# Bias residuals on VectorE, a later shift-row wait, eviction by bank and block experts by one product in a mixer and experts kernel

**Profile.** How to read it: one execution, slowest core, us unless ns; L and a number is a source line. 1 busy time by engine, 2 the same in 40 slices (tenths; PEclk the granted TensorE clock), 3 DMA queues, 4 the chain that set the end, 5 groups by cost and what they waited for, 6 DMA issues and landing times.

```text
span 1575.1 us, 22197 instructions
## 1 busy us (share of the span) xinstructions
PE 1493.6 (95%) x6777; PEld 1172.9 (74%) x6778; DVE 1395.5 (89%) x1176; ACT 1024.7 (65%) x837; POOL 228.5 (15%) x132
## 2 busy tenths in 40 slices
PE   1899999689999999999999999999999999999997
PEld 1455577568888888888888888888888888888874
DVE  4397787689999999999999999999999999999996
ACT  1112664257777777777777777777777777777763
POOL 1010613000111111111111111111111111111110
PEclk9898979789999999999999999999999999999999
DMA  9962432587999995899999999999999996798973
GB/s 331 416 222 81 146 140 92 191 326 304 383 371 373 378 373 201 336 357 377 377 377 364 373 377 383 384 357 377 381 380 379 367 382 253 295 376 346 377 261 120
DMA packets 80628, 499.46 MB, mean 317 GB/s; under 512 B 11475, under 2 KB 12215, under 8 KB 27261
## 3 DMA queue, kind: packets, MB, share of 16 engines
q1 hardware_dynamic: 48908, 324.85, 50.7%
q10 hardware_dynamic: 19008, 138.42, 21.9%
q0 software_dynamic: 12688, 35.89, 9.4%
HBM read 482.85 MB, written 27.54 MB: 324 GB/s over the span
## 4 chain that ended last, share of the span: by engine, by line
PE 82%; DVE 3%; ACT 1%; issue 0%; DMA 0%; DVEq 0%; ACTq 0%; POOLq 0%
PE ps L1586 31%; PE ps L1612 24%; PE ps L1589 16%; PE ps L1580 2%; PE ps L1569 2%; PE ps L1562 2%; PE ps L1437 2%; DVE arena L1056 0%; PE ps L1660 0%; PE ps L1656 0%; DVE rows L1063 0%; PE ps L1457 0%; PE ps L1652 0%; DVE w_ring L1140 0%; PE ps L1471 0%
## 5 line engine op out<-in xcount | busy, mean ns | idle before, releaser
L717 ACT ACTIVATE w_ring<-w_slots 128x2048 fp32r<-128x2048 f32 x272 | 518.1, 1917 | 229.8 <-PE ps L1589 139.8
L1140 DVE TENSOR_TENSOR w_ring<-w_slots,w_ring 128x2048 fp32r<-128x2048 f32 x272 | 616.8, 2288 | 29.5 <-ACT w_ring L717 25.4
L1586 PE MATMUL ps<-w_ring,xT 128*128 128x512 f32 x2176 | 556.2, 398 | 0.0
L1586 PEld LDWEIGHTS ps<-w_ring,xT 128*128 128x128 f32 x2176 | 406.3, 189 | 85.5 <-issue 0.6
L1612 PE MATMUL ps<-w_ring,aT 128*128 128x512 f32 x1632 | 379.0, 391 | 0.0
L1612 PEld LDWEIGHTS ps<-w_ring,aT 128*128 128x128 f32 x1632 | 303.9, 188 | 61.6
L1146 DVE TENSOR_TENSOR w_ring<-w_slots,w_ring 128x2048 fp32r<-128x2048 f32 x136 | 308.2, 2287 | 24.7 <-ACT w_ring L721 24.7
L1589 PE MATMUL ps<-w_ring,xT 128*128 128x512 f32 x1088 | 292.9, 391 | 0.7 <-DVE w_ring L1140 0.7
L721 ACT ACTIVATE w_ring<-w_slots 128x2048 fp32r<-128x2048 f32 x136 | 257.4, 1925 | 53.7 <-PE ps L1589 53.7
L1589 PEld LDWEIGHTS ps<-w_ring,xT 128*128 128x128 f32 x1088 | 205.2, 189 | 45.1 <-DVE w_ring L1140 1.1
L494 POOL DMA_INDIRECT ys_scratch<-arena,cur_out x33 | 89.7, 2717 | 829.6 <-ACT arena L712 753.7
(11 more groups left out here) (270 smaller groups left out, 1106.0 us busy)
## 6 DMA issues: line engine op xcount, KB each, us to landing
w_slots<-in_exp_w SPq DMA_DIRECT2D x260, 1024.0 KB, 11.6
w_slots<-in_exp_w ACTq DMA_DIRECT2D x132, 1024.0 KB, 6.9
w_slots<-in_w_mod SPq DMA_DIRECT2D x16, 1024.0 KB, 18.7
w_slots<-in_w_in SPq DMA_DIRECT2D x8, 1024.0 KB, 20.8
w_slots<-in_w_mod SPq DMA_DIRECT2D x16, 512.0 KB, 5.2
w_slots<-in_w_out SPq DMA_DIRECT2D x4, 1024.0 KB, 5.0
ys_scratch<-arena POOLq DMA_DIRECT2D x5, 512.0 KB, 7.4
arena<-in_x SPq DMA_DIRECT2D x1, 2048.0 KB, 15.0
```

The costliest lines, as they stand in the source:

```text
L717: nc.scalar.activation(w_ring[:, (k + off) % NRING, HI, :], w1_slots[:, k, :], ACT.Copy).then_inc(h_w1, 1)
L1140: V.tensor_tensor(w_ring[:, r, LO, :], w1_slots[:, k, :], w_ring[:, r, HI, :].bitcast(F32), ALU.subtract).then_inc(d_w1, 1)
L1586: T.matmul(ps[:, n, :], xT[:, x, k, :], w_ring[:, r, HI, 512 * n:512 * n + 512], start=False, stop=False)
```

**Old kernel.**

| what | value |
|---|---|
| time, median of three runs | 1575.81 us |
| profiled execution, its own time | 1576.91 us |
| profiled execution, span of the core | 1575.1 us |
| mean granted TensorE clock | 0.971 of full speed |
| PE busy | 1493.6 us (95%) |
| DVE busy | 1395.5 us (89%) |
| ACT busy | 1024.7 us (65%) |
| POOL busy | 228.5 us (15%) |
| chain that ended last, share of PE | 82% |

**Computes.**

```python
x = x + gate1[:, None, :] * (mixed @ w_out[l])
h = _modulate(_rmsnorm(x, norm2_g[l]), shift2, scale2)
x = x + gate2[:, None, :] * moe_ffn(h, router_w[l], ...)   # h * (1 + scale2) + shift2 goes in

def moe_ffn(h, ...):          # assignments sorted by expert, in blocks of 128 rows
    logits = hf @ router_w + router_b
    top_vals, top_idx = lax.top_k(logits, TOP_K)
    ...
    padded = ((sizes + EXPERT_BLOCK - 1) // EXPERT_BLOCK) * EXPERT_BLOCK
    pad_end = jnp.cumsum(padded)
    block_expert = jnp.minimum(
        jnp.searchsorted(pad_end, jnp.arange(n_blk) * EXPERT_BLOCK, side='right'), N_EXPERTS - 1)
    # per block: hh = xb @ w1[e] + b1[e]; clamped SwiGLU; act @ w2[e] + b2[e]
```

**Change tried.** The bias subtractions go from GpSimd to VectorE, placed where VectorE waits for a projection, and ScalarE's roundings of the biases move in its order accordingly. The wait for the shift row goes behind the scaling by the scale row. The turned `h2` is evicted and signalled one PSUM bank (four of eight column tiles) at a time. The block experts are counted with one expert block per partition and spread to all partitions by one TensorE product with the identity; the tables' signal comes behind that. The last tile's `h2` store is issued by GpSimd and not by SyncE, and the `x1` stores wait for `x1` itself.

```diff
 # SyncE
-                sp.wait_ge(s["v_h2"], t + 1)
-                sp.dma_start(h2_d[part(t), :], rows[:, t, :]).then_inc(st_h2, 16)
+                if t < NT - 1:
+                    sp.wait_ge(s["v_h2"], t + 1)
+                    sp.dma_start(h2_d[part(t), :], rows[:, t, :]).then_inc(st_h2, 16)
+                sp.wait_ge(s["v_x1"], t + 1)
                 sp.dma_start(x1_d[part(t), :], x1[:, t, :]).then_inc(st_x1, 16)
 # GpSimd
-            pool.wait_ge(s["g_bf"], 1)
-            nc.gpsimd.tensor_tensor(b_f32[0:96, :], b_f32[0:96, :], b_bf, ALU.subtract).then_inc(s["g_bf"], 1)
-            pool.wait_ge(s["g_bf"], 4)
-            nc.gpsimd.tensor_tensor(b_f32[64:96, :], b_f32[64:96, :], b_bf[64:96, :], ALU.subtract).then_inc(s["g_bf"], 1)
...
-            pool.wait_ge(st_h2, 16 * NT)
+            pool.wait_ge(s["v_h2"], NT)
+            pool.dma_start(h2_d[part(NT - 1), :], rows[:, NT - 1, :]).then_inc(st_h2last, 16)
+            pool.wait_ge(st_h2, 16 * (NT - 1))
+            pool.wait_ge(st_h2last, 16)
             pool.wait_ge(s["v_tables"], 1)
 # ScalarE
             def h2T_evac(t):
-                act.wait_ge(s["t_h2T"], t + 1)
-                nc.scalar.activation(colsT[:, :, part(t)], ps[:, 6:8, :].rearrange("p b (c q) -> p (b c) q", c=4),
-                                     ACT.Copy).then_inc(s["a_h2T"], 1)
-            act.wait_ge(l_be, 96)
-            act.wait_ge(s["m_mod"], 2)
-            nc.scalar.activation(b_f32[0:96, DFF:2 * DFF], b_f32[0:96, DFF:2 * DFF], ACT.Identity,
-                                 bias=cst[0:96, C_ONES:C_ONES + 1]).then_inc(b_one, 1)
-            act.wait_ge(b_one, 1)
-            nc.scalar.activation(b_bf, b_f32[0:96, :], ACT.Copy).then_inc(s["g_bf"], 1)
+                for j in range(2):
+                    act.wait_ge(s["t_h2T"], 2 * t + j + 1)
+                    nc.scalar.activation(colsT[:, 4 * j:4 * j + 4, part(t)], ps[:, 6 + j, :].rearrange("p (c q) -> p c q", c=4),
+                                         ACT.Copy).then_inc(s["a_h2T"], 1)
             for t in range(NT):
-                if t == 1:
-                    act.wait_ge(s["g_bf"], 2)
-                    nc.scalar.activation(b_bf[32:64, :], b_f32[32:64, :], ACT.Copy).then_inc(s["g_bf"], 1)
-                    nc.scalar.activation(b_bf[64:96, :], b_f32[64:96, :], ACT.Copy).then_inc(s["g_bf"], 1)
-                if t == 2:
+                if t == NT - 1:
                     act.wait_ge(s["g_bf"], 5)
                     nc.scalar.activation(b_bf[64:96, :], b_f32[64:96, :], ACT.Copy).then_inc(s["g_bf"], 1)
-                if t == NT - 1:
                     h2T_evac(t - 1)
...
+                if t == 0:
+                    act.wait_ge(l_be, 96)
+                    act.wait_ge(s["m_mod"], 2)
+                    nc.scalar.activation(b_f32[0:96, DFF:2 * DFF], b_f32[0:96, DFF:2 * DFF], ACT.Identity,
+                                         bias=cst[0:96, C_ONES:C_ONES + 1]).then_inc(b_one, 1)
+                    act.wait_ge(b_one, 1)
+                    nc.scalar.activation(b_bf, b_f32[0:96, :], ACT.Copy).then_inc(s["g_bf"], 1)
+                if t == 2:
+                    act.wait_ge(s["g_bf"], 2)
+                    nc.scalar.activation(b_bf[64:96, :], b_f32[64:96, :], ACT.Copy).then_inc(s["g_bf"], 1)
                 if 1 <= t < NT - 1:
                     h2T_evac(t - 1)
+                if t == 2:
+                    nc.scalar.activation(b_bf[32:64, :], b_f32[32:64, :], ACT.Copy).then_inc(s["g_bf"], 1)
 # VectorE
                     route(0)
+                    dve.wait_ge(s["g_bf"], 4)
+                    V.tensor_tensor(b_f32[64:96, :], b_f32[64:96, :], b_bf[64:96, :], ALU.subtract).then_inc(s["g_bf"], 1)
                 if t + 1 < NT:
                     mixT_evac(t + 1)
+                if t == 2:
+                    dve.wait_ge(s["g_bf"], 1)
+                    V.tensor_tensor(b_f32[0:96, :], b_f32[0:96, :], b_bf, ALU.subtract).then_inc(s["g_bf"], 1)
                 dve.wait_ge(s["m_out"], 2 * t + 2)
...
                 if t == 0:
-                    dve.wait_ge(s["a_rows2"], 2)
+                    dve.wait_ge(s["a_rows2"], 1)
                 h2 = rows[:, t, :]
                 link(V.scalar_tensor_tensor(h2, x1[:, t, :], st[:, 132 + t:133 + t], gs2_row, ALU.mult, ALU.mult))
+                if t == 0:
+                    dve.wait_ge(s["a_rows2"], 2)
                 V.tensor_tensor(h2, h2, sh2_row, ALU.add).then_inc(s["v_h2"], 1)
...
-            block_experts(0, FIRST_BLKS)
+            link(V.tensor_scalar(cmp_be, bend, cst[:, C_P:C_P + 1], None, ALU.is_le))
+            link(V.tensor_reduce(st[:, 149:150], cmp_be, AX.X, ALU.add))
+            V.tensor_scalar(st[:, 150:151], st[:, 149:150], float(NE - 1), None, ALU.min).then_inc(s["v_own"], 1)
...
-            dve.wait_ge(s["g_bf"], 6)
-            V.memset(st[:, 158:159], 0.0).then_inc(s["v_tables"], 1)
...
             link(V.tensor_tensor(pos, pos, memb, ALU.mult))
+            dve.wait_ge(s["m_own"], 1)
+            V.tensor_copy(egi[:], ps[:, 4, 0:MAXBLK])
+            link(V.tensor_copy(egf[:], ps[:, 4, 0:MAXBLK]))
+            dve.wait_ge(s["g_bf"], 6)
+            V.memset(st[:, 158:159], 0.0).then_inc(s["v_tables"], 1)
...
-                    if k == 5 and not tail:
-                        link(block_experts(FIRST_BLKS, FIRST_BLKS + 20))
-                        block_experts(FIRST_BLKS + 20, MAXBLK).then_inc(s["v_blocks"], 1)
 # TensorE
             def h2_turn(t):
...
-                else:
-                    pe.wait_ge(s["a_h2T"], t)
                 for k in range(KC):
+                    if k % 4 == 0 and t:
+                        pe.wait_ge(s["a_h2T"], 2 * t - 1 + k // 4)
                     last = T.transpose(ps[:, 6 + k // 4, part(k % 4)], rows[:, t, P * k:P * k + P], ident)
-                last.then_inc(s["t_h2T"], 1)
+                    if k % 4 == 3:
+                        last.then_inc(s["t_h2T"], 1)
             def router(t):
-                pe.wait_ge(s["a_h2T"], t + 1)
...
                 for k in range(KC):
+                    if k % 4 == 0:
+                        pe.wait_ge(s["a_h2T"], 2 * t + 1 + k // 4)
...
             last.then_inc(s["m_rank"], 1)
+            pe.wait_ge(s["v_own"], 1)
+            T.matmul(ps[:, 4, 0:MAXBLK], st[:, 150:151].to_broadcast([P, P]), ident[:, 0:MAXBLK],
+                     start=True, stop=True).then_inc(s["m_own"], 1)
```

More of the change, by code:

```diff
@@ L51 @@
 C_IOB = 641
-C_IOE = C_IOB + MAXBLK
+C_IOE = C_IOB
 C_TOK = C_IOE + NE
 C_DUM = C_TOK + NT
-C_RW = C_DUM + 1
+C_P = C_DUM + 1
+C_RW = C_P + 1
 C_RC = C_RW + 2
@@ L59 @@
 C_N = C_THR + S // P
-FIRST_BLKS = 8
 R_C, R_N1, R_N2, R_MIX, R_BMOD, R_CB, R_N = 0, 8, 16, 24, 32, 80, 82
@@ L74, in constants @@
     c[:, C_PM] = p % NE
-    c[:, C_IOB:C_IOB + MAXBLK] = np.arange(MAXBLK)
     c[:, C_IOE:C_IOE + NE] = np.arange(NE)
@@ L79, in constants @@
     c[:, C_DUM] = S + p
+    c[:, C_P] = p
     for ch in range(2):
@@ L227, in build @@
         cur_tok = sb("cur_tok", [P, 1], U32)
-        cmp_be = view(48, 20 * NE).rearrange("p (b e) -> p b e", b=20)
+        cmp_be = view(48, NE)
         ps = ctx.enter_context(nc.psum_tensor("ps", [P, 8, 512], F32))
@@ L252, in build @@
         l_fin = [sem(f"l_fin_{t}") for t in range(NT)]
-        st_bias, st_h2, st_out = (sem("st_" + n) for n in ("bias", "h2", "out"))
+        st_bias, st_h2, st_h2last, st_out = (sem("st_" + n) for n in ("bias", "h2", "h2last", "out"))
         names = """e_act e_glu m_modA t_par c_par c_cond a_ss v_var a_sd v_xn t_bias c_bias v_mod0 m_mod0 c_mod t_hT a_hT
@@ L258, in build @@
                    v_cx a_silu v_mixed t_mixT v_mixT m_out v_x1 v_h2 t_h2T a_h2T m_lg v_gexp a_gexp v_memb m_cnt m_rank
-                   v_tables v_blocks v_gates c_tri v_lg g_first g_bf v_chain t_rows2 a_rows2 a_woH v_woL""".split()
+                   v_tables v_gates v_own m_own c_tri v_lg g_first g_bf v_chain t_rows2 a_rows2 a_woH v_woL""".split()
         s = {n: sem(n) for n in names}
@@ L761, in step @@
                     high_w2(g - 1, 3)
-            act.wait_ge(st_h2, 16 * NT)
+            act.wait_ge(st_h2, 16 * (NT - 1))
+            act.wait_ge(st_h2last, 16)
             act.wait_ge(st_g2, 16)
@@ L771, in _ @@
             step(1, last_y=False)
-            act.wait_ge(s["v_blocks"], 1)
             with act.Fori(2, last_b + 1) as g:
@@ L1211, in _ @@
             step(1)
-            dve.wait_ge(s["v_blocks"], 1)
             with dve.Fori(2, last_b + 1) as g:
@@ L1624, in _ @@
             down(1, first=True)
-            pe.wait_ge(s["v_blocks"], 1)
             with pe.Fori(2, last_b + 1) as g:
```

**Outcome.** Change in run time: -0.29%.

| | before | after |
|---|---|---|
| time, median of 12 runs each | 1576.1 us | 1571.18 us |
| ratio after to before | | 0.9971, 95% interval 0.9963 to 0.998 |
| profiled execution, its own time | 1576.91 us | 1573.17 us |
| span of the core | 1575.1 us | 1571.3 us |

The kernel became 4.9 us faster by the medians, 3.2 to 5.8 us by the interval. Each profile is one execution of many, and the kernel after ranged from 1568.55 to 1574.24 us; the one profiled is among the slower ones.

The account below looks back on a forecast made before the run. Waits among TensorE, VectorE and ScalarE bound the stage before the first expert block, TensorE alone the blocks behind; 3.0 + 1.0 + 0.15 + 0.7 = 4.8 us gained, giving 1571.0 us, range 1568.8 to 1573.8 us.

Parts of the forecast that it names:

- The main cause: Between output projection and first expert block: GpSimd's subtractions stretch VectorE's addition from 1.2 to 6.16 us; first scaling takes 3.01.
- its step from 3 to 4.8 us: Third row tile: turned rows about 3 us earlier, the next projection half about 4.8 us earlier.
- The shift wait and the subtractions: Ahead of the first expert block: both moves together bring the last normalised rows about 3.0 us earlier.
- What VectorE pays: Two subtractions on VectorE, 3.5 to 3.7 us each; the second delays the last tile 0.7 us, its square 1.3 more.
- Eviction by bank: Last tile's router: half of the 3.62 us router product overlaps the second half, saving about 1.0 us.
- The tables: Ahead of the tables: the single product for block experts saves 0.1 to 0.2 us, summed as 0.15.
- The first block: VectorE's first expert block loses two comparison rounds of about 2 us; only TensorE's 0.71 us wait returns.
- The end of the run: Behind the stage every block is TensorE alone, so the stage's gain should reach the end undiminished.
- The slower side: Last tile behind its old place and last row store holding the first gather: together 1579 us, chance of slower 0.04.

**Why the prediction held, and which of its terms were off.**

Forecast were 1571.0 us and a gain of 4.8; measured were 1571.18 us and a gain of 4.9 us. "The stage" is the stretch from the second row tile's first projection product to the first expert block's bias product, 76.90 us before and 72.55 us after. The steps:

**The main cause held.** The forecast was that GpSimd's two bias subtractions stretch VectorE's additions and scaling, and that without them, and with the shift wait moved, the third tile's turned rows come 3 us and the next projection half 4.8 us earlier. Measured were 3.05 us for the start of the third tile's first half, 4.66 us for its second half and 5.06 us for the fourth tile. The forecast gave no reason for its step from 3 to 4.8 us; the measured step of 1.61 us is TensorE's clock, which behind the wait of 3.13 us was 0.77 over the half's 24 products (7.38 us), and 1.00 without that wait (5.77 us). The main cause of the measured gain is this: while GpSimd subtracted for 6.05 us, VectorE operations of 1.23 and 1.28 us lasted 6.16 and 3.01 us. With the subtractions put back on GpSimd and ScalarE's roundings in their old order, in the kernel after, 3.20 of the 4.35 us that the stage had gained were lost, and the time was 1573.07 us. With one more GpSimd subtraction that no engine waits for in the stage, one addition took 5.02 us instead of 1.23, the stage was 3.81 us longer and the time 1574.22 us.

Where the operands lie goes with it: beside that added instruction the product with one operand in PSUM kept its 1.22 us, the addition with both in SBUF did not. The Trainium skill says the same in "SBUF — State Buffer", section "Who interferes with whom": a VectorE instruction with two SBUF inputs contends with a GpSimd instruction that reads SBUF, the port pair that they share is an exclusive lock, and the order of issue decides who blocks. The traces agree: in five cases of three kernels GpSimd's instruction had started first and the held operation ended 1.08 or 1.09 us behind the end of GpSimd's, wherever it had begun.

**The shift wait and the subtractions are one gain, not two.** The prediction summed them together, and that was needed. With the subtractions moved to VectorE in the kernel before, and nothing else changed but the order of ScalarE's roundings, the stage gained 1.93 us. With the shift wait put back ahead of the scaling in the kernel after, it lost 1.16 us. With the shift wait late but GpSimd still subtracting, the scaling started 2.2 us earlier and ended no earlier.

**What VectorE pays** was set at 3.5 to 3.7 us for each subtraction; it is 3.35 us. The first fits its wait for a projection, as forecast: VectorE was free at 269.09 us, the projection had ended at 268.87. The forecast that the second one delays the last tile by 0.7 us, and that ScalarE's third copy and an eviction delay the square by 1.3 us more, came out at 0.6 us (the projection ended at 282.47, VectorE was free at 283.06) and 1.4 us (the residual row stood at 285.58, the square started at 286.99). The last normalised rows came 2.91 us earlier, forecast 3.0. Beside VectorE's 3.35 us the same subtraction took GpSimd 6.05 us, 1.8 times as long; the Trainium skill ("GPSIMD Engine Reference", section "Elementwise — side-by-side cycle accounting") has 1.96 times for an addition of 2048 columns, which this agrees with roughly.

**Eviction by bank** was set at 1.0 us and is worth 1.2: the stage was 73.74 us with one eviction and 72.55 with two, and TensorE's wait of 1.26 us for the eviction was gone. **The tables** gained 0.15 us between the last logits and the first one-hot, as forecast; this is read from the two traces, and no run changed the block experts' list there alone.

**The first block was mis-sized.** The forecast took TensorE's one visible wait, 0.71 us, as all that the removed comparisons return. With two rounds of comparisons put back into the kernel after TensorE waited 0.84 us, and its products behind the wait took 1.20 us instead of 0.92: about 1.1 us in all. The larger difference of the two profiles, 27.09 against 25.38 us from the block's bias product to its first clamp, holds another 0.66 us, by which the first weight tile's products were slower before.

**The end of the run was left out.** The forecast said that what the stage gives up reaches the end undiminished. In the profiled execution 2.8 us of it did not: behind a wait of 3.68 us, equal in both, the last products took 15.14 us and not 12.32. Whether this belongs to the change is open. Over eight traces of eight kernels the same work took 12.3 us in three, 13.9 in four and 15.1 in one. The three are the three kernels that keep the comparisons in VectorE's first block: the kernel before, the same with the bias subtractions on VectorE, and the kernel after with the comparisons put back. All five without them took 13.9 us or more. With one trace for each kernel this may be chance, or taking the comparisons out may move the work against TensorE's clock at the end and cost more there than the 1.1 us that it returns; the one time with the comparisons put back was 1569.93 us, against a median of 1571.18 without them.

**That 4.8 and 4.9 lie so close is partly luck.** By the traces the forecast's terms came to 2.9 + 1.2 + 0.15 + 1.1, about 5.4 us, and the medians show 4.9, within an interval of 3.2 to 5.8 us. Two terms were set too low by 0.6 us together, and what was not forecast took about 0.5 us of it by the medians; what part of that is chance was not settled.

**The slower side did not come.** It wanted the last row tile behind its old place, and the last row store, now on GpSimd's queue, to hold the first gather. The last tile came 2.91 us earlier. The store was issued at 292.22 and landed 9.3 us later, at 301.5; the gather started at 306.49, released by the token list. Before, the store landed at 306.6 and the gather started at 311.52. Neither held it; the store's move alone was not tried.

**What to carry to other kernels.**

An instruction of an idle engine can cost the busy one as much as running it there would: GpSimd's two subtractions made VectorE's held operations 1.73 and 4.93 us longer, 6.66 us in all, and on VectorE they took 6.70 us. The gain lies in where the time stands: the held operations were on the chain, the subtractions stand mostly where VectorE waits for a projection. Look in the timeline for operations that last several times their usual length and end just behind a GpSimd instruction, and ask which operands lie in SBUF. Letting an operation start earlier pays only when nothing else holds it, so two parts of a change can be worth 1.9 and 0 us alone and 3.1 together, as the moved subtractions and the later shift wait were. VectorE's work inside a block that TensorE bounds is priced by TensorE's gap behind it, not by its own length: 4.2 us of comparisons cost about 1.1 us in the block.

**What was not expected of the hardware.**

An operation held by GpSimd ended 1.08 to 1.09 us behind GpSimd's end, in all five cases, against 1.23 to 1.28 us for the same operation undisturbed. GpSimd's subtraction took the same 6.05 us for 96 and for 32 partitions of 3072 columns. And the granted clock behind a wait of one length, 3.68 us, differed from trace to trace: the mean over 17 us was 1.00 in the kernel before and 0.81 in the kernel after, that is, part of it at 1.2 and not 2.4 GHz, worth 2.8 us of 1571.
